# A transformer layer on eight cores: norm statistics from one VectorE sum and two matmuls, in place of eight matmuls

## The chip, the cores and the metric

The kernel runs on all 8 cores of one Trainium2 chip, one sequence of the batch on each; the cores exchange nothing. TensorE (PE in the profile) multiplies matrices, with its weight loads shown apart as PEld. VectorE (DVE) does elementwise work and sums along the free axis. ScalarE (ACT) applies functions. GpSimd (POOL) and SyncE (SP) mostly start transfers here. The time is that of the slowest core in microseconds, as a median of several runs.

## The reference, cut to what matters

```
def rmsnorm(x, g):
    xf = x.astype(jnp.float32)
    y = xf * lax.rsqrt(jnp.mean(xf * xf, axis=-1, keepdims=True) + EPS)
    return (y * g.astype(jnp.float32)).astype(x.dtype)
...
    for _ in range(DEPTH):
        h = modulate(rmsnorm(x, norm1_g), sh1, sc1)
        x = x + 0.5 * g1[:, None, :] * swiglu(h, ffn1_w_gate, ffn1_w_up, ffn1_w_down)
        h = modulate(rmsnorm(x, norm2_g), sh2, sc2)
        x = x + g2[:, None, :] * hybrid_mixer(h, w_in, forget_bias, conv_w, group_norm_g, w_out)
        h = modulate(rmsnorm(x, norm3_g), sh3, sc3)
        x = x + 0.5 * g3[:, None, :] * swiglu(h, ffn2_w_gate, ffn2_w_up, ffn2_w_down)
    return rmsnorm(x, final_g)
```

A core has 4096 positions of 1024 features. `modulate` multiplies by one plus a scale and adds a shift; both come from the conditioning vector by a product with a large matrix. `swiglu` is silu(h Wg) times (h Wu), then times Wd, with 2816 hidden features.

## The kernel before, in words

The sequence is cut into 8 tiles of 512 positions. Features lie on the partitions, so a tile is eight slices (dc 0 to 7) of 128 features by 512 positions. The **first half** of the program runs the first feed-forward block over all tiles, with its gate and up weights resident in SBUF. The **second half** runs the mixer and the second feed-forward block. The change touches the first half only, which takes about the first 1070 us.

Tiles 0 and 1 run interleaved; tiles 2 to 7 run one after the other in `ffn1(i)`, which exists once for each engine: L406 (TensorE), L767 (ScalarE), L1058 (VectorE). A tile's 22 hidden blocks (fc 0 to 21) come in two parts, fc 0 to 11 and fc 12 to 21. For each block TensorE does 8 gate matmuls and 8 up matmuls (L366). ScalarE takes the silu of the gate (`silu`, L748), and VectorE multiplies it with the up result (`gated`, L1020) into one of twelve activation tiles `actT`. After each part TensorE runs eight down groups (`down`, L386), of 12 matmuls each in the first part and 10 in the second. Each group reads all of the part's activation tiles, one per matmul, and VectorE adds it to the residual tile `xb` (L1031). After a product, VectorE may also multiply and add rows of the conditioning product (`ada_row`, L956 and L959), which GpSimd's queue brings in.

Groups take the eight PSUM banks in turn. A group can begin when the one that had its bank eight groups earlier has been read. Every engine runs its instructions in the order written; waits on semaphores order the engines against each other.

**The norms.** A norm's statistics need the sum of squares over 1024 features, for each position. ScalarE squares the eight slices (`square`, L695) into the bf16 tiles `sq0` to `sq7`. TensorE multiplies each by the matrix `mean_b`, which holds 1/1024 everywhere, and adds the eight up in one bank (`norm_stats`, L354). ScalarE makes the inverse root out of it (`rstd`, L711 and L713). VectorE multiplies slice by slice (`nm`, L1004), and ScalarE adds the shift (`h1`, L724, into `hT`; `h2`, L734, into `sq`). Two norms fall into each tile i from 2 on:

- **n2(i-1)**, the norm before the mixer, of the tile just finished. Its squares are taken in blocks 1 to 4, its statistics matmuls follow block 5, `rstd` stands in block 6, and its `nm` and `h2` stand in blocks 7 to 10. GpSimd's queue stores the result to DRAM (L1500). In tile 2 all this lies later (statistics after block 12).
- **n1(i+1)**, the norm before the first feed-forward block, of the next tile. In tiles 3 to 7 its squares are taken in blocks 16 to 19, its statistics follow block 20, and the eight `nm` stand behind the product of block 21 and ahead of the second part's down groups. In tile 2 the statistics follow the fourth down group.

**SyncE's queue** is also one fixed order. In each tile it stores the tile before, loads the eight down weights of the first part, loads the next tile's `xb`, and then loads the eight down weights of the second part. The load of the next `xb` writes over the tile that n2 reads, so it waits for all `nm` of n2:

```
            def load_x(i):
                if i >= 4:
                    sp.wait_ge(d_x1s[i % 2], 16 * (i // 2 - (i % 2 == 0)))
                    sp.wait_ge(v_nm2, 8 * (i - 2))
...
                load_d1(i, 0)
                load_x(i + 1)
                load_d1(i, 1)
```

Of the kernel before, what the change touches and what calls it, by code (L numbers as in the profile page):

```python
# [7 lines left out]
BF16 = mybir.dt.bfloat16  # L8
AF = mybir.ActivationFunctionType
ALU = mybir.AluOpType  # L10

NB = 8
TB = 512
# [67 lines left out]
def build_program():  # L81
# [33 lines left out]
    with ExitStack() as st:  # L115
        base = [nc.sbuf_base + (-nc.sbuf_base) % 64]

        def at(name, off, shape, dt):
            return nc.alloc_sbuf_tensor_at(name, shape, dt, offset=off)
# [42 lines left out]
        o_osb = room(4096)  # L162
        osb = [at(f"osb{k}", o_osb + 2048 * k, [128, TB], F32) for k in range(2)]
        o_sq = room(4096)
        sq = [at(f"sq{k}", (o_sq if k < 4 else o_osb) + 1024 * (k % 4), [128, TB], BF16) for k in range(8)]
        csb = at("csb", o_osb, [128, TB], F32)
        y1 = [at(f"y1{k}", o_sq + 2048 * k, [128, TB], F32) for k in range(2)]
        csq = [at(f"csq{k}", o_sq + 2048 + 1024 * k, [128, TB], BF16) for k in range(2)]
# [58 lines left out]
        d_out = [sem(f"d_out{k}") for k in range(2)]  # L227

        pe_done = sem("pe_done")

        p_const, p_ones = sem("p_const"), sem("p_ones")

# [75 lines left out]
            return d_x[i % 2], 16 * (i // 2 if i % 2 == 0 and i > 0 else 1 if i == 0 else i // 2 - 1)  # L308

        NORMS = norms_in_order()  # L310

        sq_before = {}
        for m, name in enumerate(NORMS):
# [4 lines left out]
        def tensor_program(e):  # L318
# [30 lines left out]
            def norm_stats(kind, i):  # L349
                m = norm_no[(kind, i)]  # L350
                ps = open_group((kind, i), a_ln, m + 1)
                for dc in range(8):
                    pe.wait_ge(a_sq, sq_before[(kind, i)] + dc + 1)
                    mm = e.matmul(ps[:], mean_b[:], sq[dc][:], start=(dc == 0), stop=(dc == 7))  # L354
                close_group(mm, (kind, i))
# [50 lines left out]
            def ffn1(i):  # L406
                for h, (f0, nf) in enumerate(FH):
                    for fc in range(f0, f0 + nf):
                        gate_up(i, fc)
                        if fc == (12 if i == 2 else 5):  # L410
                            norm_stats("n2", i - 1)
                        if fc == 20 and i > 2:
                            norm_stats("n1", i + 1)
                    for dc in range(8):
                        down(i, h, dc)
                        if i == 2 and h == 1 and dc == 3:
                            norm_stats("n1", 3)

# [250 lines left out]
        def scalar_program(e):  # L669
# [95 lines left out]
                h1(2)  # L765

            def ffn1(i):  # L767
                s0, r0, h0 = (8, 13, 16) if i == 2 else (1, 6, 7)
                for fc in range(NFC):
                    silu(i, fc)  # L770
                    if s0 <= fc < s0 + 4:
                        square("n2", i - 1, 2 * (fc - s0))
                        square("n2", i - 1, 2 * (fc - s0) + 1)
                    if fc == r0:
                        rstd("n2", i - 1)
                    if h0 <= fc < h0 + 4:
                        h2(i - 1, 2 * (fc - h0))
                        h2(i - 1, 2 * (fc - h0) + 1)
                    if i > 2 and 16 <= fc <= 19:
                        square("n1", i + 1, 2 * fc - 32)  # L780
                        square("n1", i + 1, 2 * fc - 31)
                if i == 2:
                    for dc in range(8):
                        square("n1", 3, dc)
                rstd("n1", i + 1)
                h1(i + 1)
# [150 lines left out]
        def vector_program(e):  # L937
# [55 lines left out]
            def nm(kind, i, dc):  # L993
# [8 lines left out]
                if dc >= 2:  # L1002
                    dve.wait_ge(h, n - 1)
                e.scalar_tensor_tensor(nt[dc % 2][:], xb[i % 2][:, dc, :], acol[:, l * 8 + dc:l * 8 + dc + 1],  # L1004
                                       r[:], ALU.mult, ALU.mult).then_inc(sem, 1)

            def nt_free(kind, i):

                if kind == "n1":
                    dve.wait_ge(a_h1, 8 * i + 8)  # L1010
                elif kind == "n2":
                    dve.wait_ge(a_h2, 8 * i)
                else:
                    dve.wait_ge(a_h3, 8 * i + 8)
# [41 lines left out]
                            nm("n1", 2, d)  # L1056

            def ffn1(i):  # L1058
                h0 = 16 if i == 2 else 7
                for h, (f0, nf) in enumerate(FH):  # L1060
                    if h == 1:
                        dve.wait_ge(pe_done, G.end[("d1", i, 0, 7)])
                    else:
                        dve.wait_ge(pe_done, G.end[("d1", 0 if i == 2 else i - 1, 1, 7)])
                    for fc in range(f0, f0 + nf):
                        gated(i, fc)
                        if h0 <= fc < h0 + 4:
                            if fc == h0:
                                nt_free("n1", i)
                                dve.wait_ge(v_mods, 3)  # L1070
                            nm("n2", i - 1, 2 * (fc - h0))
                            nm("n2", i - 1, 2 * (fc - h0) + 1)
                    if h == 1 and i > 2:
                        nt_free("n2", i - 1)
                        for dc in range(8):
                            nm("n1", i + 1, dc)
                    for dc in range(8):
                        down(i, h, dc)
                        if i == 2 and h == 1 and dc == 3:
                            nt_free("n2", 1)  # L1080
                            for d in range(8):
                                nm("n1", 3, d)
# [323 lines left out]
        def gpsimd_program(e):  # L1406
# [101 lines left out]
            for q in range(44, 176):  # L1508
                i, fc = ORDER[q]
                for k in rows_at(q):  # L1510
                    if k + NROW < 144:
                        load_row(k + NROW)
                f0 = 17 if i == 2 else 8
                if f0 <= fc < f0 + 4:
                    store_h2(i - 1, 2 * (fc - f0))
                    store_h2(i - 1, 2 * (fc - f0) + 1)
# [129 lines left out]
```

## Time and profile before

| | us |
|---|---|
| median of 3 runs (3026.91 to 3056.63) | 3037.17 |
| the profiled execution, its own time | 3047.15 |
| its span, on the slowest core (core 5) | 3045.6 |
| spans of the eight cores | 3016.0 to 3045.6 |
| PE busy | 2913.0 (96%) |
| ACT busy | 1489.0 (49%) |
| DVE busy | 1126.4 (37%) |

The profile shows one execution, on core 5 unless a row's heading names another. A row of the timeline gives the start, the time that the merged instructions cover, the engine, the line, the operation, output and input, how many were merged, and in brackets how long the engine sat idle before them and what ended that. A matmul is shown with 0.38 us although one follows the other every 0.216 us, since they overlap; so times on TensorE are best read from start to start.

### The profile page before, as it was taken

To read this page: it belongs to the slowest core of one execution; us is meant where nothing else is said; L and a number is where in the kernel's file an instruction comes from. 1 tells how busy PE (TensorE), PEld (TensorE's weight loads), DVE (VectorE), ACT (ScalarE), POOL (GpSimd) and SP (SyncE) were. 2 spreads that over 40 slices of the span, in tenths; PEclk is the share of its full clock that TensorE was granted. 3 is DMA by queue.
4 is the path that set the end of the run, shared out by engine and by line. 5 is a ranking of instruction groups with operands and counts; after the bars stand their busy time and mean duration, and the time that the engine had idled before them with its cause. 6 is when DMAs were issued, how large, how long until landed. Compare 5 with 4: busy or idle time off the path is not lost.

```text
span 3045.6 us, 42955 instructions; the slowest of 8 cores (3016.0 to 3045.6 us)
## 1 busy us (share of the span) xinstructions
PE 2913.0 (96%) x13840; PEld 1252.6 (41%) x13840; DVE 1126.4 (37%) x1832; ACT 1489.0 (49%) x2483; POOL 179.9 (6%) x322
## 2 busy tenths in 40 slices
PE   4999999999999979999999999999999999999997
PEld 2444344444444434444443343344334333433343
DVE  4323333443333344344353343243225222521343
ACT  4112132422323354545546646656774776588631
POOL 1010211111110000000000000000000000000000
PEclk8999789999999979999999999999999999999999
DMA  9484959778576334454363353235226222612253
GB/s 246 104 151 108 215 115 201 148 164 199 123 173 148 116 118 153 125 153 158 110 190 120 100 178 121 92 118 173 78 72 198 89 79 65 199 55 71 85 179 117
DMA packets 109462, 411.45 MB, mean 135 GB/s; under 512 B 14208, under 2 KB 14208, under 8 KB 102400
## 3 DMA queue, kind: packets, MB, share of 16 engines
q1 hardware_dynamic: 86112, 294.37, 31.9%
q0 software_dynamic: 23136, 114.33, 17.7%
q8 instruction: 122, 2.00, 0.3%
q14 instruction: 92, 0.75, 0.1%
HBM read 404.99 MB, written 72.37 MB: 157 GB/s over the span
## 4 chain that ended last, share of the span: by engine, by line
PE 87%; ACT 4%; DMA 3%; issue 3%; DVE 2%; SPq 0%; POOL 0%; DVEq 0%; ACTq 0%; POOLq 0%
PE pb L517 19%; PE pb L366 17%; PE pb L529 10%; PE pb L386 9%; PE pb L579 8%; PE pb L439 5%; PE pb L500 5%; PE pb L627 4%; PE pb L472 4%; PE pb L460 2%; PE pb L354 2%; DMA ada_late<-ada 1%; ACT pt L808 1%; PE pb L445 1%; DVE mod_acc L959 1%
## 5 line engine op out<-in xcount | busy, mean ns | idle before, releaser
L808 ACT ACTIVATE pt<-pb,biasT 128x512 bf16<-128x512 f32 (+3 forms) x1152 | 686.1, 650 | 335.4 <-PE pb L439 224.8
L517 PE MATMUL pb<-hF,wsl 128*128 128x512 bf16 x2816 | 733.4, 383 | 24.8 <-DVE sg L1177 19.9
L517 PEld LDWEIGHTS pb<-hF,wsl 128*128 128x128 bf16 x2816 | 261.6, 98 | 353.7 <-issue 88.9
L748 ACT ACTIVATE sl<-pb 128x512 bf16<-128x512 f32 x176 | 104.4, 594 | 541.9 <-PE pb L366 538.2
L366 PE MATMUL pb<-hT,W1g 128*128 128x512 bf16 x1408 | 347.0, 389 | 4.4 <-ACT hT L724 4.0
L579 PE MATMUL pb<-pt,Vc 128*128 128x512 bf16 (+3 forms) x1152 | 330.9, 367 | 18.4 <-DVE osb L1203 14.0
L529 PE MATMUL pb<-actT,wsl 128*128 128x512 bf16 x1408 | 342.4, 379 | 2.7 <-DVE xb L1192 2.7
L366 PE MATMUL pb<-hT,W1u 128*128 128x512 bf16 x1408 | 343.5, 388 | 0.0
L1177 DVE SCALAR_TENSOR_TENSOR sg<-th,pb 128x512 bf16<-128x512 f32 x176 | 120.9, 687 | 521.3 <-ACT th L867 455.0
L386 PE MATMUL pb<-actT,wd 128*128 128x512 bf16 x1192 | 272.2, 390 | 5.8 <-DVE actT L1020 5.8
L1020 DVE TENSOR_TENSOR actT<-pb,sl 128x512 bf16<-128x512 f32 x154 | 106.4, 691 | 367.4 <-PE pb L366 312.2
L695 ACT ACTIVATE sq<-xb 128x512 bf16<-128x512 f32 x256 | 145.9, 621 | 151.2 <-DMA xb<-xc 47.2
L439 PE MATMUL pb<-qT,KT 64*128 64x512 bf16 (+3 forms) x1152 | 215.7, 371 | 3.9 <-ACT pt L808 3.2
L366 PEld LDWEIGHTS pb<-hT,W1g 128*128 128x128 bf16 x1408 | 140.3, 100 | 178.9 <-issue 39.1
L366 PEld LDWEIGHTS pb<-hT,W1u 128*128 128x128 bf16 x1408 | 140.2, 100 | 173.9 <-issue 30.9
L529 PEld LDWEIGHTS pb<-actT,wsl 128*128 128x128 bf16 x1408 | 133.3, 98 | 160.2 <-issue 17.0
L1192 DVE SCALAR_TENSOR_TENSOR xb<-pb,gcol,xb 128x512 f32<-128x512 f32 x128 | 95.4, 750 | 255.9 <-PE pb L529 255.8
L386 PEld LDWEIGHTS pb<-actT,wd 128*128 128x128 bf16 x1192 | 119.1, 100 | 155.4 <-issue 36.6
L1185 DVE TENSOR_TENSOR actT<-pb,sg 128x512 bf16<-128x512 f32 x176 | 121.6, 691 | 165.5 <-PE pb L517 159.9
L500 PE MATMUL pb<-hT,wsl 128*128 128x512 bf16 x768 | 171.5, 381 | 2.9 <-DMA wsl<-sin 2.9
L1004 DVE SCALAR_TENSOR_TENSOR nt<-xb,acol,rs 128x512 f32<-128x512 f32 x192 | 135.6, 748 | 77.5 <-ACT rs L713 62.0
L439 PEld LDWEIGHTS pb<-qT,KT 64*128 64x128 bf16 x1152 | 55.6, 93 | 248.9 <-issue 248.7
(135 smaller groups left out, 2294.8 us busy)
## 6 DMA issues: line engine op xcount, KB each, us to landing
wsl<-sin SPq DMA_DIRECT2D x88, 512.0 KB, 5.2
wsl<-s2g SPq DMA_DIRECT2D x88, 512.0 KB, 3.7
wsl<-s2u SPq DMA_DIRECT2D x88, 512.0 KB, 3.6
ada_late<-ada POOLq DMA_DIRECT2D x96, 256.0 KB, 7.3
wsl<-s2d SPq DMA_DIRECT2D x64, 384.0 KB, 3.1
wsl<-s2d SPq DMA_DIRECT2D x64, 320.0 KB, 2.9
wd<-s1d SPq DMA_DIRECT2D x48, 384.0 KB, 19.8
wsl<-sout SPq DMA_DIRECT2D x32, 512.0 KB, 4.2
```

Of the source, the lines that this page charges most:

```text
L366: mm = e.matmul(ps[:], W[:, fc, kc, :], hx[:, kc, :], start=(kc == 0), stop=(kc == 7))
L386: mm = e.matmul(ps[:], dv[:, j, :], act_tile(i, j), start=(j == 0), stop=(j == nf - 1))
L439: mm = e.matmul(both[half][:, n0:TB], KT[b0:b0 + 64, pr, kb * 128:(kb + 1) * 128], qT[b0:b0 + 64, pr, n0:TB], start=True, stop=(dq < 0))
L472: mm = e.matmul(ps[:], wv[:, kc, s_ * 128:(s_ + 1) * 128], hT[:, kc, :], start=(kc == 0), stop=(kc == 7))
L500: mm = e.matmul(ps[:], wv[:, kc, (cc % 2) * 128:(cc % 2 + 1) * 128], hT[:, kc, :], start=(kc == 0), stop=(kc == 7))
L517: mm = e.matmul(ps[:], wv[:, kc, (fc % 2) * 128:(fc % 2 + 1) * 128], hF[:, kc, :], start=(kc == 0), stop=(kc == 7))
L529: mm = e.matmul(ps[:], dv[:, j, :], actT[:, j, :], start=(j == 0), stop=(j == nf - 1))
L579: mm = e.matmul(po[:, n0:TB], Vc[:, kb, pr, c0:c0 + 128], pt[(2 * s + half) % 6][:, n0:TB], start=(kb == 0), stop=(kb == nkb - 1))
L627: mm = e.matmul(ps[:], wv[:, kc, (dc % 2) * 128:(dc % 2 + 1) * 128], yT[:, kc, :], start=(kc == 0), stop=(kc == 7))
L695: e.activation(sq[dc][:], xb[i % 2][:, dc, :], AF.Square).then_inc(a_sq, 1)
L808: e.activation(pt[(2 * s + half) % 6][:, n0:TB], ps[:, n0:TB], AF.Exp, bias=biasT[:, kb, h:h + 1], scale=0.125).then_inc(a_p, 1)
L1004: e.scalar_tensor_tensor(nt[dc % 2][:], xb[i % 2][:, dc, :], acol[:, l * 8 + dc:l * 8 + dc + 1], r[:], ALU.mult, ALU.mult).then_inc(sem, 1)
```

## The change

For 11 of the first half's norms the eight statistics matmuls become two. These are n2(1) to n2(6) and n1(4) to n1(8); the list is `SUMMED`. VectorE sums the eight square tiles into one f32 tile with `tensor_reduce`. Its input is `sq_all` seen as [partition, position, slice], so that neighbours in the sum lie 1024 bytes apart. It then writes the sum's bf16 rounding (`sum_hi`) and the remainder (`sum_lo`), and TensorE multiplies these two by `mean_b`. A new semaphore `v_sum` orders the three steps and the matmuls behind them. The sum stands behind the product of block 5 (n2; block 12 in tile 2) or block 20 (n1), where the statistics matmuls stood on TensorE. The matmuls stand later: two blocks later for n2, and for n1 behind the second part's second down group (dc 1). `rstd`, `nm`, `h2` and the stores of n2 move two blocks later in tiles 3 to 7, to blocks 8, 9 to 12, and 10 to 13. In tile 2 only `rstd` moves.

```
+        sq_all = at("sq_all", o_osb, [128, 8, TB], BF16)
+        sq = [sq_all[:, (k + 4) % 8, :] for k in range(8)]
+        sum_hi = at("sum_hi", o_wsl + 15360, [128, TB], BF16)
+        sum_lo = at("sum_lo", o_act + 21504, [128, TB], BF16)
...
+        SUMMED = [name for name in NORMS if name[0] == "n2" and name[1] < NB - 1 or name[0] == "n1" and name[1] > 3]
...
             def norm_stats(kind, i):
                 m = norm_no[(kind, i)]
                 ps = open_group((kind, i), a_ln, m + 1)
+                if (kind, i) in SUMMED:
+                    pe.wait_ge(v_sum, 3 * SUMMED.index((kind, i)) + 3)
+                    e.matmul(ps[:], mean_b[:], sum_hi[:], start=True, stop=False)
+                    mm = e.matmul(ps[:], mean_b[:], sum_lo[:], start=False, stop=True)
+                    close_group(mm, (kind, i))
+                    return
...
-                        if fc == (12 if i == 2 else 5):
+                        if fc == (14 if i == 2 else 7):
                             norm_stats("n2", i - 1)
-                        if fc == 20 and i > 2:
-                            norm_stats("n1", i + 1)
                     for dc in range(8):
                         down(i, h, dc)
+                        if i > 2 and h == 1 and dc == 1:
+                            norm_stats("n1", i + 1)
...
-                s0, r0, h0 = (8, 13, 16) if i == 2 else (1, 6, 7)
+                s0, r0, h0 = (8, 15, 16) if i == 2 else (1, 8, 9)
...
+            def square_sum(kind, i):
+                n = SUMMED.index((kind, i))
+                r = rs[0] if kind == "n1" else rs[1]
+                dve.wait_ge(a_sq, sq_before[(kind, i)] + 8)
+                e.tensor_reduce(r[:], sq_all[:].rearrange("p k t -> p t k"), AXIS.X, ALU.add).then_inc(v_sum, 1)
+                if n > 0:
+                    dve.wait_ge(pe_done, G.end[SUMMED[n - 1]])
+                dve.wait_ge(v_sum, 3 * n + 1)
+                e.tensor_copy(sum_hi[:], r[:]).then_inc(v_sum, 1)
+                dve.wait_ge(v_sum, 3 * n + 2)
+                e.tensor_tensor(sum_lo[:], r[:], sum_hi[:], ALU.subtract).then_inc(v_sum, 1)
...
             def ffn1(i):
-                h0 = 16 if i == 2 else 7
+                h0 = 16 if i == 2 else 9
...
                         gated(i, fc)
+                        if fc == (12 if i == 2 else 5):
+                            square_sum("n2", i - 1)
+                        if fc == 20 and i > 2:
+                            square_sum("n1", i + 1)
...
-                f0 = 17 if i == 2 else 8
+                f0 = 17 if i == 2 else 10
```

Rows of the instruction order follow, first of the kernel before and then of the changed one; the lines of the changed kernel are its own. VectorE, tile 3, from the product of block 20 to the first additions of the down groups (the first row is that product; `mod_acc` rows are the conditioning product). Before:

```order
L1020 TENSOR_TENSOR actT_70<-pb6,sl2_99 128x512
L959 SCALAR_TENSOR_TENSOR mod_acc1_66<-ada_late1_125,scol_145,mod_acc1_66 128x512
L1020 TENSOR_TENSOR actT_70<-pb1,sl0_97 128x512
L959 SCALAR_TENSOR_TENSOR mod_acc1_66<-ada_late2_126,scol_145,mod_acc1_66 128x512
L1004 SCALAR_TENSOR_TENSOR nt0_115<-xb0_67,acol_148,rs0_133 128x512
```

Changed:

```order
L1044 TENSOR_TENSOR actT_70<-pb6,sl2_99 128x512
L971 SCALAR_TENSOR_TENSOR mod_acc1_66<-ada_late1_120,scol_140,mod_acc1_66 128x512
L1023 TENSOR_REDUCE rs0_128<-sq_all_102 128x512
L1027 CAST sum_hi_103<-rs0_128 128x512
L1029 TENSOR_TENSOR sum_lo_104<-rs0_128,sum_hi_103 128x512
L1044 TENSOR_TENSOR actT_70<-pb0,sl0_97 128x512
L971 SCALAR_TENSOR_TENSOR mod_acc1_66<-ada_late2_121,scol_140,mod_acc1_66 128x512
L1016 SCALAR_TENSOR_TENSOR nt0_110<-xb0_67,acol_143,rs0_128 128x512
```

The product of block 21 now has the three instructions of the sum ahead of it.

TensorE, tile 3, the changed kernel from block 21 on (L378 gate and up, L398 down; before, eight rows of L354 stood ahead of the first row):

```order
L378 MATMUL pb7<-hT_69,W1g_43 128x512 x8
L378 MATMUL pb0<-hT_69,W1u_44 128x512 x8
L398 MATMUL pb1<-actT_70,wd10_60 128x512 x10
L398 MATMUL pb2<-actT_70,wd11_61 128x512 x10
L360 MATMUL pb3<-sum_hi_103,mean_b_133 128x512
L361 MATMUL pb3<-sum_lo_104,mean_b_133 128x512
L398 MATMUL pb4<-actT_70,wd12_62 128x512 x10
```

The statistics now lie behind two down groups, and the last of the ten matmuls of the first down group reads the product of block 21.

VectorE, tile 3, the changed kernel from the product of block 10 on (the last row is the first down addition):

```order
L1044 TENSOR_TENSOR actT_70<-pb1,sl1_98 128x512
L971 SCALAR_TENSOR_TENSOR mod_acc0_65<-ada_late4_123,scol_140,mod_acc0_65 128x512
L1016 SCALAR_TENSOR_TENSOR nt0_110<-xb0_67,acol_143,rs1_129 128x512
L1016 SCALAR_TENSOR_TENSOR nt1_111<-xb0_67,acol_143,rs1_129 128x512
L1044 TENSOR_TENSOR actT_70<-pb3,sl2_99 128x512
L1016 SCALAR_TENSOR_TENSOR nt0_110<-xb0_67,acol_143,rs1_129 128x512
L1016 SCALAR_TENSOR_TENSOR nt1_111<-xb0_67,acol_143,rs1_129 128x512
L1055 SCALAR_TENSOR_TENSOR xb1_68<-pb4,gcol_144,xb1_68 128x512
```

Here only six of n2's eight multiplies stand ahead of the first part's down additions; before, all eight did. The last two now follow the product of block 12.

## Rows read from the trace of the kernel before

**Rows 1.** The page, sections 1 and 2: TensorE's busy share, its clock in slices.

```profile
PE 2913.0 (96%) x13840; PEld 1252.6 (41%) x13840; DVE 1126.4 (37%) x1832; ACT 1489.0 (49%) x2483; POOL 179.9 (6%) x322
...
PEclk8999789999999979999999999999999999999999
```

**Rows 2.** The page, section 4: the chain that ended last, by engine.

```profile
PE 87%; ACT 4%; DMA 3%; issue 3%; DVE 2%; SPq 0%; POOL 0%; DVEq 0%; ACTq 0%; POOLq 0%
```

**Rows 3.** TensorE's timeline, tile 4: blocks 20 and 21, statistics, second down groups.

```profile
666.35 1.89 PE L366 MATMUL pb<-hT,W1u 128*128 128x512 bf16 x8
668.08 1.89 PE L354 MATMUL pb<-sq,mean_b 128*128 128x512 bf16 x8
...
671.53 1.89 PE L366 MATMUL pb<-hT,W1u 128*128 128x512 bf16 x8
673.26 17.43 PE L386 MATMUL pb<-actT,wd 128*128 128x512 bf16 x80
```

**Rows 4.** VectorE's timeline, tile 4: product, conditioning row, products of blocks 9 and 11.

```profile
592.50 0.69 DVE L1020 TENSOR_TENSOR actT<-pb,sl 128x512 bf16<-128x512 f32 x1 [2.10 <-PE pb L366]
593.11 0.74 DVE L959 SCALAR_TENSOR_TENSOR mod_acc<-ada_late,scol,mod_acc 128x512 f32<-128x512 f32 x1
...
608.85 0.69 DVE L1020 TENSOR_TENSOR actT<-pb,sl 128x512 bf16<-128x512 f32 x1 [1.40 <-ACT sl L748]
...
617.01 0.69 DVE L1020 TENSOR_TENSOR actT<-pb,sl 128x512 bf16<-128x512 f32 x1 [1.40 <-ACT sl L748]
```

**Rows 5.** TensorE's timeline, tile 4: block 5, its statistics, and the first down groups.

```profile
590.43 1.89 PE L366 MATMUL pb<-hT,W1u 128*128 128x512 bf16 x8
592.16 1.89 PE L354 MATMUL pb<-sq,mean_b 128*128 128x512 bf16 x8
...
614.61 2.54 PE L386 MATMUL pb<-actT,wd 128*128 128x512 bf16 x11
617.85 18.50 PE L386 MATMUL pb<-actT,wd 128*128 128x512 bf16 x85 [0.70 <-DVE actT L1020]
```

**Rows 6.** VectorE's groups by line and shape: count, busy us, mean ns, idle before.

```profile
L1168 DVE TENSOR_TENSOR gsrc<-gsrc,y 128x512 f32<-128x512 f32 x32 | 22.2, 692 | 5.5 <-DVE y L1163 5.5
...
L1145 DVE CAST KT<-pb 128x512 bf16<-128x512 f32 x32 | 19.8, 680 | 0.0
...
L1101 DVE CAST Vc<-pb 128x256 bf16<-128x256 f32 x32 | 13.2, 414 | 0.0
...
L956 DVE TENSOR_SCALAR mod_acc<-ada_late,scol 128x512 f32<-128x512 f32 x12 | 5.7, 477 | 0.0
```

**Rows 7.** The instructions of line 1550 on GpSimd: duration min, median, max in ns.

```profile
L1550 POOL TENSOR_TENSOR csq<-gsrc x32: 1028/1038/1040, 1101.8 to 2764.7; 128x512 bf16<-128x512 f32 x32
```

**Rows 8.** TensorE's timeline on cores 2, 4 and 2: matmuls right behind a stall.

```profile
352.50 20.21 PE L386 MATMUL pb<-actT,wd 128*128 128x512 bf16 x83 [2.49 <-DVE actT L1020]
...
1084.69 3.90 PE L500 MATMUL pb<-hT,wsl 128*128 128x512 bf16 x16 [1.78 <-DMA wsl<-sin]
...
1065.72 5.30 PE L500 MATMUL pb<-hT,wsl 128*128 128x512 bf16 x16 [2.80 <-DMA wsl<-sin]
```

**Rows 9.** Timelines of ScalarE and VectorE behind the statistics of n1(3), tile 2.

```profile
440.06 1.28 ACT L711 ACT_TABLE_LOAD   x1 [3.66 <-PE pb L354]
...
449.12 2.72 DVE L1031 SCALAR_TENSOR_TENSOR xb<-pb,gcol,xb 128x512 f32<-128x512 f32 x4
```

**Rows 10.** SyncE's timeline, tile 4; landing times of the `xb` loads after 500 us.

```profile
615.71 0.33 SPq L1339 DMA_DIRECT2D xb<-xc  x1
618.31 20.11 SPq L1305 DMA_DIRECT2D wd<-s1d  x8
...
DMA to landing us min/median/max: 13.8/17.3/19.7
```

**Rows 11.** The page, section 5: ScalarE's silu and squares.

```profile
L748 ACT ACTIVATE sl<-pb 128x512 bf16<-128x512 f32 x176 | 104.4, 594 | 541.9 <-PE pb L366 538.2
...
L695 ACT ACTIVATE sq<-xb 128x512 bf16<-128x512 f32 x256 | 145.9, 621 | 151.2 <-DMA xb<-xc 47.2
```

More of the change, by code:

```diff
@@ L10 @@
 ALU = mybir.AluOpType
+AXIS = mybir.AxisListType
 NB = 8
@@ L164, in build_program @@
         o_sq = room(4096)
-        sq = [at(f"sq{k}", (o_sq if k < 4 else o_osb) + 1024 * (k % 4), [128, TB], BF16) for k in range(8)]
+        sq_all = at("sq_all", o_osb, [128, 8, TB], BF16)
+        sq = [sq_all[:, (k + 4) % 8, :] for k in range(8)]
+        sum_hi = at("sum_hi", o_wsl + 15360, [128, TB], BF16)
+        sum_lo = at("sum_lo", o_act + 21504, [128, TB], BF16)
         csb = at("csb", o_osb, [128, TB], F32)
@@ L229, in build_program @@
         pe_done = sem("pe_done")
+        v_sum = sem("v_sum")
         p_const, p_ones = sem("p_const"), sem("p_ones")
```

## The prediction

> **What bounds the kernel now.** I read the page first. TensorE is busy 96% of the span, at full clock but for short stretches [rows 1], and makes 87% of the chain that ended last [rows 2]. So a microsecond taken from TensorE is worth a microsecond, if nothing makes it wait. TensorE's timeline gives the unit: a group of eight matmuls steps by 1.727 us (666.35 to 668.08), or 0.216 us each, and one hidden block of 16 takes 3.45 us [rows 3]. The eight statistics matmuls of n1 stand in this stream without a gap, and so do those of n2 [rows 3, 5].
>
> Next the engines beside it. VectorE has one product of 0.69 us in each block, mostly with a conditioning row of 0.74 us, and waits 2 us for TensorE [rows 4]. It looks free for 5 us of extra work. But it works in order, and TensorE needs its products soon at the ends of the two parts: a down group reads all products of its part. In the first part this already shows. The cycle of product, row and two norm multiplies takes (617.01 - 608.85) / 2 = 4.08 us against TensorE's 3.45, so the last product comes at 617.01 and TensorE's twelfth down matmul waits for it [rows 4, 5]. From start to start, 617.85 - 614.61 is 3.24 us for 11 matmuls of 2.37 us: 0.87 us lost, in four tiles alike.
>
> **The change, part by part.** The sum is made against the profiled execution, 3047.15 us with its span of 3045.6; the median of the runs, 3037.2, lies 10 us lower, and I carry the difference over to it.
>
> *Removed:* 11 times six matmuls of 0.216 us [rows 3], **-14.2 us**.
>
> *The sum's own time.* `tensor_reduce` reads 8 x 512 = 4096 elements. From 256 to 512 elements a cast grows by 680 - 414 = 266 ns, so 1.04 ns per element and 0.15 us fixed [rows 6]. That gives 4.27 + 0.15 = 4.42 us. No row reads with a stride of 1024 bytes. Lower bound: the fastest row of 512 elements, 477 ns [rows 6], is 0.64 ns per element, 2.8 us. Upper bound: the slowest of any engine, GpSimd's 1038 ns [rows 7], taken whole as 2.03 ns per element: 8.4 us with the fixed part. I take 4.42, since it has the engine and the one-output-type slope nearest to it. The bf16 rounding costs 0.48 (f32 in SBUF, 477 ns) and the remainder 0.69 [rows 6]. A dependent instruction waits 5.5 / 32 = 0.17 us for the one before [rows 6], twice. In all 5.9 us.
>
> *n1, tiles 3 to 7.* Count from the end of block 20 on TensorE. The product starts 0.34 us later (590.43 + 1.73 = 592.16, product at 592.50) [rows 4, 5], the row 0.61 after that, the sum 0.66 after that: 1.61. It ends at 7.5. The product of block 21 is behind it and ends at 8.15; TensorE resumed 0.15 us after such an end (617.01 + 0.69, then 617.85), so at 8.3. It needs it for the tenth matmul of the first down group, at 3.45 + 9 x 0.216 = 5.4. Before, nothing waited here [rows 3]. **A stall of 2.9 us** in four tiles, 2.2 in tile 7, which has no conditioning rows: +13.8.
>
> *What such a stall does to the clock.* On core 2, behind 2.49 us idle, 83 matmuls took 20.21 us, where 85 took 18.50 on core 5 [rows 5, 8]: at least 1.7 us more. Behind 2.80 us, 16 matmuls took 5.30 against 16 x 0.216 + 0.16 = 3.6: 1.7 more. Behind 1.78 us, 3.90: 0.3 more [rows 8]. The profile's idle is 0.17 short of start to start, so my 2.9 is its 2.7: +1.7 each, and 1.0 for tile 7: +7.8.
>
> *Behind the stall* come the statistics, `rstd`, eight norm multiplies, then the first down addition, which frees the bank of the eighth down group. From table load to the end of the first addition it took 449.12 + 0.75 - 440.06 = 9.8 us [rows 9]; TensorE has five down groups of 2.16, 10.8 us. Hidden, with about 0.7 us to spare; each microsecond beyond would cost one per tile.
>
> *n2.* The sum ends 7.5 us after block 5 and its matmuls can start at 7.7; TensorE is there after two blocks, 6.9. A stall of 0.8 in four tiles, 0.1 in tile 7, and 0 to 1.3 in tile 2 (three conditioning rows there): +3.9. Too short to cost clock.
>
> *n2's multiplies moved.* Only two slow cycles now lie ahead of block 11's product, not three. It ends 0.6 us earlier relative to TensorE: -0.57 in four tiles, -2.3.
>
> *Moved on the queues.* The load of the next `xb` waits for n2's last multiply, which was ready when the first down groups began (load issued at 615.71) [rows 10]. Now it stands behind block 12's product, past the down groups: 6.7 us into the second part, which begins at 617.85 + 18.34 = 636.2. So it is issued 27 us later, at about 642.9 in that count, and the eight down weights of the second part, which were issued at 618 to 638 [rows 10], queue behind it on SyncE. The first squares of n1 come after the silu of block 16: block 20 ends at 668.08, so block 16's gate ends at 652.5, the silu at 653.1. A load lands 13.8 to 19.7 us after issue [rows 10], at 657 to 663. **ScalarE stands 4 to 10 us waiting for `xb`**, where it had 18 us to spare. TensorE is three blocks ahead of the banks that this holds, and ScalarE catches up: a silu and two squares take 594 + 2 x 621 ns less overlap, 1.8 us at most of each 3.45 [rows 11]. The last square follows the landing by 6 us, so up to 18.6 us of landing nothing is late; then each microsecond delays the sum and lengthens the stall by one. The down weights, 8 x 320 KB, must arrive from 35 us into the part; I expect that they do. GpSimd's stores of n2 move too; their tiles are overwritten from block 16 on, three blocks after the last store is issued. Together I take **+4** (0.8 us in each of five tiles).
>
> Sum: -14.2 + 13.8 + 7.8 + 3.9 - 2.3 + 4 = **+13 us**, 0.4%: the profiled execution's 3047 would be 3060, and the median 3050.
>
> **A rule of the skill against the change.** The rows above give only the bounds 2.8 and 8.4 us. The Trainium skill, Vector Engine (DVE) Microarchitecture Reference, section Measured stream behaviour on trn2, has a two-input operation at 1.73 ns per column when one source hops 4 KiB at every element, and a one-input operation that alternates between two regions at full rate. As an estimate from that page, the first would make the sum's 4.42 into 7.2 us and the total +55; the second would leave it. No row here shows either.
>
> **The rivals.**
>
> *The sum pays for every jump (slower).* For it: each of the 4096 reads lies 1024 bytes from the one before, which no row has. Against: the operation has one input and writes only every eighth element. Each microsecond lengthens the n1 stall by one in five tiles and the n2 stall in six, and from a stall of about 2.5 the n2 places lose 1.7 of clock too. At 1.53 ns per element (6.4 us) that is +22 + 9 = +31 more, total 3081; at the upper bound +44 + 11 more, 3105. It decides, to slower by over 1%, from 1.3 to 1.4 ns per element (5.6 to 5.9 us) on. **20%.**
>
> *The moved transfers are late (slower).* For it: 2 MB and 2.5 MB now leave in one burst, beside GpSimd's loads. Landing at 25 us instead of 17 holds the last square 6.3 us too long, in five tiles: +32 - 4, total 3078. Against: in its present place the same load shares the engines too and needs 20 us at most. It decides from a landing of 25 us, or from down weights that come later than 40 us into the part. **10%.**
>
> *The stalls stay under what drops the clock, and the loads hide.* -7.8 - 4: +1, 3038. **20%.**
>
> *VectorE's work is hidden whole (gain).* Only if block 21's product were not behind the sum: -14.2 - 2.3, 3021. The order of instructions speaks against it. **3%.** The change does what it says; that it is not there is no case.
>
> **The numbers.** The forecast has the rest, 47%, at 3050. Its own range is 3035 to 3068: the runs before lie 30 us apart, and a median is good to some 10. The range reaches from 3024 (the sum at its lower bound has no n2 stalls, n1 stalls of 1.3 us and no clock loss, so -14.2 - 2.3 + 5.7, with hidden loads 3026, less a little scatter) into the slow rivals, to 3092. One per cent, 30 us, is about what can be told from no change. Faster: 3%. Slower: most of the first two rivals and a little of the forecast, 27%. Within: 70%.
>
> **What would show it.** `TENSOR_REDUCE` at 4.4 us, or nearer 7. TensorE's wait for `actT` in the first down group of the second part: 2.7 in tiles 3 to 6, half clock behind it. The wait for the statistics matmuls behind block 7: 0.8. ScalarE's squares waiting for the `xb` load in tiles 3 to 7. Idle ahead of the twelfth down matmul of the first part: 0.1 in place of 0.70. By the terms above each of tiles 3 to 6 grows by 3.0 us, tile 7 by 1.5, and tile 2 shrinks by 0.6. I am wrong if the sum is slow, or if a bank or a down weight, not the product, ends TensorE's waits.

## The result: slower by 1.7%, and the profile after

| | before | changed |
|---|---|---|
| median of 4 runs, us | 3046.9 | 3091.76 |
| lowest run, us | 3026.91 | 3078.72 |
| span of the profiled execution, core 5, us | 3045.6 | 3101.7 |
| PE busy, us | 2913.0 | 2922.3 |
| DVE busy, us | 1126.4 | 1213.6 |

The ratio of the changed kernel to the one before is 1.0169, with a 95% interval of 1.0104 to 1.0233. In some runs the cores of one die have a lower clock and take longer (each kernel above had one such run, of over 3290 us, and the medians count it), so the ratios compare only undisturbed runs, and a few experiments below have none. By the ratio the change costs about 51 us (32 to 71).

Lines of the changed kernel's page. The first is TensorE's busy share, the second its clock in slices of the span, the third the chain that ended last. They answer to [rows 1, 2]:

```profile
PE 2922.3 (94%) x13774; PEld 1251.5 (40%) x13774; DVE 1213.6 (39%) x1865; ACT 1492.3 (48%) x2483; POOL 179.9 (6%) x322
...
PEclk8999999999999977999999999999999999999998
...
PE 83%; DVE 5%; DMA 5%; ACT 3%; issue 3%; SPq 0%; DVEq 0%; POOL 0%; ACTq 0%; POOLq 0%
```

TensorE has 66 matmuls fewer in the program and is busy longer, because some of the others ran at a lower clock. VectorE went from 2% of the chain to 5%. Its new instruction is the reason. The rows of the three lines that make the sum, with the shortest, median and longest duration in ns:

```profile
L1023 DVE TENSOR_REDUCE rs<-sq_all x11: 7091/7117/7149, 375.2 to 1051.5; 128x512 f32<-128x4096 bf16 x11
...
L1027 DVE CAST sum_hi<-rs x11: 427/427/428, 382.4 to 1058.7; 128x512 bf16<-128x512 f32 x11
...
L1029 DVE TENSOR_TENSOR sum_lo<-rs,sum_hi x11: 691/692/694, 382.9 to 1059.3; 128x512 bf16<-128x512 f32 x11
```

The reduction takes **7.12 us**, not 4.42. The other two steps are as forecast (0.43 and 0.69).

**The place of n1.** VectorE's timeline at block 20 of tile 4 in the changed kernel, then TensorE's from block 21's up matmuls on:

```profile
663.34 0.69 DVE L1044 TENSOR_TENSOR actT<-pb,sl 128x512 bf16<-128x512 f32 x1 [2.10 <-PE pb L378]
663.95 0.74 DVE L971 SCALAR_TENSOR_TENSOR mod_acc<-ada_late,scol,mod_acc 128x512 f32<-128x512 f32 x1
664.61 7.09 DVE L1023 TENSOR_REDUCE rs<-sq_all 128x512 f32<-128x4096 bf16 x1
671.80 0.43 DVE L1027 CAST sum_hi<-rs 128x512 bf16<-128x512 f32 x1
672.33 0.69 DVE L1029 TENSOR_TENSOR sum_lo<-rs,sum_hi 128x512 bf16<-128x512 f32 x1
672.94 0.69 DVE L1044 TENSOR_TENSOR actT<-pb,sl 128x512 bf16<-128x512 f32 x1
```
```profile
664.73 1.89 PE L378 MATMUL pb<-hT,W1u 128*128 128x512 bf16 x8
666.46 2.11 PE L398 MATMUL pb<-actT,wd 128*128 128x512 bf16 x9
673.77 4.85 PE L398 MATMUL pb<-actT,wd 128*128 128x512 bf16 x11 [5.21 <-DVE actT L1044]
678.42 0.63 PE L360 MATMUL pb<-sum_hi,mean_b 128*128 128x512 bf16 x1
678.85 0.63 PE L361 MATMUL pb<-sum_lo,mean_b 128*128 128x512 bf16 x1
679.27 3.05 PE L398 MATMUL pb<-actT,wd 128*128 128x512 bf16 x13
```

The last product, at 672.94, is that of block 21. Nine down matmuls ran, and the tenth waited for it. From 666.46 to 673.77 is 7.31 us, for nine matmuls of 0.216: 5.4 us lost, where [rows 3] had a closed stream of 80. Behind it, 13 matmuls took 679.27 - 673.77 = 5.50 us in place of 2.81, another 2.7 us. The granted clock is seen by stretches (columns: busy time of PE, PEld, DVE, ACT and POOL with counts, the clock, the transfers' share, GB/s):

```profile
544.00:549.50 5.50, 5.49 (x13) 1.95 (x14) 0.52 (x1) 0.00 (x0) 0.54 (x1) 0.50 0.86 266
549.50:562.00 12.50, 12.50 (x59) 5.71 (x58) 8.72 (x13) 8.07 (x11) 0.00 (x0) 0.99 0.03 10
```

That is the same place in tile 3: 0.50 behind the stall, 1.2 GHz of the 2.4, then full again.

**The place of n2.** TensorE's timeline at the statistics behind block 7, tile 4:

```profile
594.30 0.59 PE L360 MATMUL pb<-sum_hi,mean_b 128*128 128x512 bf16 x1 [3.13 <-DVE sum_lo L1029]
594.68 0.63 PE L361 MATMUL pb<-sum_lo,mean_b 128*128 128x512 bf16 x1
595.10 3.09 PE L378 MATMUL pb<-hT,W1g 128*128 128x512 bf16 x8
598.02 1.89 PE L378 MATMUL pb<-hT,W1u 128*128 128x512 bf16 x8
...
610.11 21.17 PE L398 MATMUL pb<-actT,wd 128*128 128x512 bf16 x96
```

A stall of 3.3 us from start to start, and 10 matmuls in 3.72 us (594.30 to 598.02) in place of 2.16, so 1.6 us of clock. The last line shows the gain: all 96 down matmuls of the first part in one stream, where [rows 5] had 0.87 us lost ahead of the twelfth.

A clean measure runs through all experiments: the **period of a tile**, from the start of the second part's first down group to the same in the next tile. Three such periods lie between tile 3 and tile 6. In the kernel before they are 119.9 us on every core; in the changed one 129.7 (666.46 to 796.18 on core 5). The terms above add up to it: -2.6 for the matmuls, +5.4 and +2.7 at n1, +3.3 and +1.6 at n2, -0.9 in the first part, +9.5 of the 9.8 us seen. From tile 2 to tile 7 core 0 took 600.8 us before and 638.6 after. The n2 stall of tile 2 ahead of that stretch and the n1 stall of tile 7 behind it add some 5.5 us each, so the traces show about 49 us, near the 51 of the ratio.

The clock terms are not the same everywhere. In 5 of the 24 periods (8 cores, three each), all on cores 1 to 4, the period was 126.7 to 127.1. There the same stalls cost less clock. On core 1, tiles 3 and 4, the rows that match those of core 5 are:

```profile
541.20 4.03 PE L398 MATMUL pb<-actT,wd 128*128 128x512 bf16 x11 [5.22 <-DVE actT L1044]
...
590.18 0.38 PE L360 MATMUL pb<-sum_hi,mean_b 128*128 128x512 bf16 x1 [3.14 <-DVE sum_lo L1029]
590.40 0.38 PE L361 MATMUL pb<-sum_lo,mean_b 128*128 128x512 bf16 x1
590.61 1.89 PE L378 MATMUL pb<-hT,W1g 128*128 128x512 bf16 x8
592.34 1.89 PE L378 MATMUL pb<-hT,W1u 128*128 128x512 bf16 x8
```

Behind 5.22 us idle 13 matmuls took 4.30 us (to 545.50), so 1.5 lost and not 2.7. Behind 3.14 us idle ten took 2.16 (590.18 to 592.34), so nothing was lost. What decides between the two is not shown.

### The profile page after: what moved, and what is told of

Its sections match the earlier page's. It is cut to its first block, busy times and chain, and to the rows that moved or that the text cites. A ratio compares the mean times of both kernels' runs of the same rounds, so it can differ in the third digit from the quotient of the medians.

```text
span 3101.7 us, 42812 instructions; the slowest of 8 cores (3065.9 to 3101.7 us)
## 1 busy us (share of the span) xinstructions
PE 2922.3 (94%) x13774; PEld 1251.5 (40%) x13774; DVE 1213.6 (39%) x1865; ACT 1492.3 (48%) x2483; POOL 179.9 (6%) x322
## 4 chain that ended last, share of the span: by engine, by line
PE 83%; DVE 5%; DMA 5%; ACT 3%; issue 3%; SPq 0%; DVEq 0%; POOL 0%; ACTq 0%; POOLq 0%
PE pb L529 19%; PE pb L378 16%; PE pb L541 10%; PE pb L398 8%; PE pb L591 8%; PE pb L451 5%; PE pb L512 5%; PE pb L639 4%; PE pb L484 3%; DVE rs L1023 3%; PE pb L472 2%; DMA wsl<-sin 1%; PE pb L366 1%; DMA ada_late<-ada 1%; ACT pt L820 1%
## 5 line engine op out<-in xcount | busy, mean ns | idle before, releaser
L378 PE MATMUL pb<-hT,W1g 128*128 128x512 bf16 x1408 | 347.1, 389 | 5.9 <-ACT hT L736 5.5
L378 PE MATMUL pb<-hT,W1u 128*128 128x512 bf16 x1408 | 335.7, 382 | 0.0
L398 PE MATMUL pb<-actT,wd 128*128 128x512 bf16 x1192 | 278.5, 394 | 29.5 <-DVE actT L1044 29.0
L707 ACT ACTIVATE sq_all<-xb 128x512 bf16<-128x512 f32 x256 | 146.5, 622 | 165.4 <-DMA xb<-xc 63.2
L378 PEld LDWEIGHTS pb<-hT,W1g 128*128 128x128 bf16 x1408 | 140.7, 101 | 181.5 <-issue 27.2
L378 PEld LDWEIGHTS pb<-hT,W1u 128*128 128x128 bf16 x1408 | 138.7, 98 | 168.6 <-issue 5.5
L398 PEld LDWEIGHTS pb<-actT,wd 128*128 128x128 bf16 x1192 | 120.0, 101 | 182.8 <-issue 56.1
L1213 DVE TENSOR_TENSOR actT<-pb,sg 128x512 bf16<-128x512 f32 x176 | 121.7, 691 | 164.5 <-PE pb L529 156.7
L512 PE MATMUL pb<-hT,wsl 128*128 128x512 bf16 x768 | 179.5, 394 | 4.7 <-DMA wsl<-sin 4.7
```

The costliest lines, as they stand in the source:

```text
L378: mm = e.matmul(ps[:], W[:, fc, kc, :], hx[:, kc, :], start=(kc == 0), stop=(kc == 7))
L398: mm = e.matmul(ps[:], dv[:, j, :], act_tile(i, j), start=(j == 0), stop=(j == nf - 1))
L512: mm = e.matmul(ps[:], wv[:, kc, (cc % 2) * 128:(cc % 2 + 1) * 128], hT[:, kc, :], start=(kc == 0), stop=(kc == 7))
L707: e.activation(sq[dc][:], xb[i % 2][:, dc, :], AF.Square).then_inc(a_sq, 1)
L1213: e.tensor_tensor(actT[:, name[2] - f0, :], ps[:], sg2[n % 2][:], ALU.mult).then_inc(v_act2, 1)
```

## The experiments

Periods are in us. Experiments 1, 2, 3 and 4 have no ratio, and their periods are read on cores 0 to 3.

**1. The same elements, read in their order in memory.** One line differs, and the norms are wrong:

```
-                e.tensor_reduce(r[:], sq_all[:].rearrange("p k t -> p t k"), AXIS.X, ALU.add).then_inc(v_sum, 1)
+                flat = sq_all[:].rearrange("p k t -> p (k t)")
+                e.tensor_reduce(r[:], flat.rearrange("p (t k) -> p t k", k=8), AXIS.X, ALU.add).then_inc(v_sum, 1)
```

> The changed kernel, with one edit: the reduction reads the same 4096 elements in the order in which they lie in memory (eight neighbours to a sum), so its result is not the sum of squares over the eight slices and the norms come out wrong. Count of elements, output and place are the same. Theory (the hop of 1024 bytes at each element costs 2.7 us): the reduction takes 4.4 us in place of 7.12; the tenth down matmul's stall falls from 5.2 to about 2.5, the one before the n2 statistics from 3.1 to 0.4 to 0.8, and the clock loss behind the latter goes; the period of a tile (first down group of the second part to the next one) falls from 129.7 to 122 to 123; the ratio to the kernel before is 1.003 to 1.006. Rival (a reduction of bf16 costs 1.7 ns per element whatever its order): 7.1 us, 129.7, 1.017.

The reduction's row on core 0, and TensorE's first down group of the second part in two tiles on the same core:

```profile
L1024 DVE TENSOR_REDUCE rs<-sq_all x11: 4407/4412/4414, 378.6 to 1008.0; 128x512 f32<-128x4096 bf16 x11
```
```profile
655.17 3.63 PE L398 MATMUL pb<-actT,wd 128*128 128x512 bf16 x11 [2.53 <-DVE actT L1045]
...
776.84 2.53 PE L398 MATMUL pb<-actT,wd 128*128 128x512 bf16 x11 [2.53 <-DVE actT L1045]
```

4.41 us: the order of reading costs the 2.7 us, as nothing else of the instruction was changed. The two stalls are 2.5 and 0.4 us idle, as expected, and the period is mostly 121.7 or 120.0, a little below what I had written (122 to 123). The second pair of rows shows why it has two values: behind the same idle of 2.53 us, eleven matmuls took 3.63 us once and 2.53 the other time. So a stall of 2.5 us costs clock in some tiles and none in others: in tiles 3 to 6 of cores 0 to 3 it cost some in 5 of 16 places.

**2. A hop of 16 bytes in place of 1024.** The eight addends lie 8 elements apart, and the norms are wrong again:

```
+                e.tensor_reduce(r[:].rearrange("p (a t) -> p a t", t=8),
+                                flat.rearrange("p (a j t) -> p a t j", j=8, t=8), AXIS.X, ALU.add).then_inc(v_sum, 1)
```

> The changed kernel, with one edit: the reduction's inner step is 16 bytes (8 elements) in place of 1024, over the same 4096 elements, so the norms come out wrong. If every read that is not a neighbour of the one before pays, whatever the distance, it takes 7.1 us as now; if only far hops pay, 4.4 us; if short hops pay more than far ones, over 7.1 us, up to 10. The period of a tile follows: 129.7, 122 to 123, or up to 136.

```profile
L1024 DVE TENSOR_REDUCE rs<-sq_all x11: 7247/7262/7300, 387.7 to 1087.8; 128x512 f32<-128x4096 bf16 x11
```

7.26 us in this row, which is of core 6, and the period 129.7 on core 2. A near hop costs a little more than a far one; the far hop's reduction takes 7.12. Of the three steps tried (2, 16 and 1024 bytes) only the one to the neighbour is fast. Steps between 2 and 16 bytes were not tried.

**3. The moves alone.** All norms have eight statistics matmuls again, at the changed places, with no sum:

```
-                if (kind, i) in SUMMED:
...
-                        if fc == (12 if i == 2 else 5):
-                            square_sum("n2", i - 1)
-                        if fc == 20 and i > 2:
-                            square_sum("n1", i + 1)
```

> The changed kernel with its moves alone: all norms have their eight statistics matmuls again, at the changed places (behind block 7, behind the second down group), with rstd, multiplies, stores and the xb load where the change put them, and no sum on VectorE. My theory: the moves cost nothing and shorten the first part's stall by 0.87 to 0.2 us: period 119.1 to 119.3 against 119.9 before, ratio 0.998 to 1.000, although ScalarE waits 2 to 6 us for xb in blocks 16 and 17. Rival (the late xb load and the down weights behind it reach TensorE): period above 121, ratio above 1.005, with TensorE waiting for a bank, a down weight or a square.

The period is 119.3 on core 3, and on core 0 in two of three. ScalarE's waits on core 0 between 450 and 1050 us (total, count, longest), then TensorE's for down weights, on core 0 between 300 and 1120 and on core 1 between 450 and 1050:

```profile
ACT sq_all L701 <- DMA xb<-xc: 4.7, 2, 3.4
```
```profile
PE pb L392 <- DMA wd<-s1d: 0.3, 1, 0.3
...
PE pb L392 <- DMA wd<-s1d: 5.3, 4, 2.3
```

ScalarE does wait for the late `xb`, and TensorE does not wait for its squares in these tiles. Of the down weights 0.3 us reach TensorE on core 0, but 5.3 us on core 1 and 3.4 on core 2, where periods of 120.8 to 121.8 show up. So the moves gain 0.6 us a tile, where I had put +0.8 for the loads, only as long as the down weights are in time, and the rival was right on two of the four cores. Experiments 7 and 9 come back to it.

**4, 8 and 10. The sum spread over the blocks.** Seven additions, each of whole slices, stand behind the products of blocks 1 to 4 (n2) and 16 to 19 (n1). Rounding and remainder follow a block later, and tile 2 is left as before:

```
+            def square_add(kind, i, k):
+                n = SUMMED.index((kind, i))
+                r = rs[0] if kind == "n1" else rs[1]
+                dve.wait_ge(a_sq, sq_before[(kind, i)] + k + 1)
+                if k == 1:
+                    e.tensor_tensor(r[:], sq[0][:], sq[1][:], ALU.add).then_inc(v_sum, 1)
+                elif k > 1:
+                    dve.wait_ge(v_sum, 9 * n + k - 1)
+                    e.tensor_tensor(r[:], r[:], sq[k][:], ALU.add).then_inc(v_sum, 1)
...
+                        for kind, at_fc, m in (("n2", 1, i - 1), ("n1", 16, i + 1)):
+                            if i > 2 and at_fc <= fc < at_fc + 4:
+                                square_add(kind, m, 2 * (fc - at_fc))
+                                square_add(kind, m, 2 * (fc - at_fc) + 1)
```

> A version that keeps the two statistics matmuls and takes the sum out of one long instruction: VectorE adds each pair of squares to the f32 sum behind the product of the block in which ScalarE makes them (seven additions of 128x512 over four blocks, each reading whole slices in order), and the rounding and the remainder follow one block later. Statistics matmuls stand behind block 6 (n2) and block 21 (n1), rstd in block 7, n2's multiplies in blocks 8 to 11. Tile 2 is left as before, so 10 norms have it. Theory (TensorE pays only for what stands between a block's product and its need, and the additions fit in VectorE's 2 us of idle time a block): no stall is added, the first part's 0.87 us stays, period 119.9 - 2.6 = 117.3, ratio 0.995 to 0.998. Rival (more work on VectorE makes the products late anyway): stalls in front of down matmuls of over 1 us, period above 119, ratio 1.000 or more.

The period is 117.3 to 117.4 on cores 0 to 3; 117.3 was expected. VectorE's timeline of it, blocks 4 and 5 of a tile on core 0:

```profile
563.54 0.69 DVE L1052 TENSOR_TENSOR actT<-pb,sl 128x512 bf16<-128x512 f32 x1 [1.37 <-PE pb L378]
564.15 0.74 DVE L971 SCALAR_TENSOR_TENSOR mod_acc<-ada_late,scol,mod_acc 128x512 f32<-128x512 f32 x1
564.81 1.48 DVE L1027 TENSOR_TENSOR rs<-rs,sq_all 128x512 f32<-128x512 f32 x2
566.99 0.69 DVE L1052 TENSOR_TENSOR actT<-pb,sl 128x512 bf16<-128x512 f32 x1 [0.70 <-PE pb L378]
```

Product, conditioning row and two additions end at 566.29, and VectorE still waits 0.70 us for TensorE. The work hides, as no piece is longer than the idle time of its block. This version differs from the change in more than the sum: ten norms have it and not eleven, and its statistics matmuls and n2's multiplies stand one block earlier (n1's ahead of the down groups).

The run was repeated for its ratio.

> The spread sum once more, unchanged, for its ratio, since most runs of the first time fell in disturbed states: period 117.3, ratio 0.994 to 0.997 to the kernel before.

Measured: ratio 0.9964, interval 0.9928 to 0.9999; period 117.34 on core 4. A third time, beside experiment 9 on another chip:

> The spread sum as in the first form (n2's multiplies in blocks 8 to 11, xb load ahead of the down weights and issued before the second part), beside the run above on the same chip: period 117.3 on all cores, no wait for down weights, ratio 0.994 to 0.997. If the order of the queue alone made the difference, the run above is 0.6 us a tile faster than this one.

Measured: ratio 0.9957, interval 0.9942 to 0.9973; no wait for down weights, and the period 117.3 to 117.4 on cores 0 to 3, but 117.3 to 119.4 on the other four, so "on all cores" did not come true. **This version is faster than both kernels**, by 0.4% against the one before.

**5 and 6. The two places apart.** In one run only the n1 norms are changed, in the other only n2:

```
+        SUMMED = [name for name in NORMS if name[0] == "n1" and name[1] > 3]
...
+        SUMMED = [name for name in NORMS if name[0] == "n2" and name[1] < NB - 1]
```

> The change for n1 alone (five norms; n2's statistics, rstd, multiplies and stores as before). If the two places add up as the traces say, the period of a tile at full clock is 119.9 - 1.3 + 5.4 + 2.7 = 126.7 (matmuls removed, stall of the tenth down matmul, half clock behind it), with the first part's stall of 0.87 still there. Rival (n1's stall is made by VectorE being late from n2's sum): the stall ahead of the tenth down matmul falls well under 5 us without it.

> The change for n2 alone (six norms; n1's statistics behind block 20 as before). Period at full clock 119.9 - 1.3 + 3.3 + 1.8 - 0.9 = 122.8 (matmuls removed, stall ahead of the statistics, half clock behind it, the first part's stall gone). With the other half run the differences to 119.9 should add up to the 9.8 us of the whole change; if they don't, the two places act on one another.

Each was run once and has no ratio: 3070.61 us for n1 alone and 3056.44 for n2 alone, where the kernel before mostly had 3028 to 3067 on the same chip. n1 alone: periods of 125.4 to 127.1, mostly 126.1 to 126.6, with TensorE's stall at 5.21 us idle as in the whole change. n2 alone: 122.7 to 122.8 on cores 5 and 7, and up to 128.8 elsewhere (on core 6, which waited 4.1 us for down weights). The differences to 119.9 are about 6.5 and 2.9, together 9.4 of 9.8. So the places add up, and n1's stall does not come from a VectorE still late from n2. Core 4 of the second run also shows something that the whole change hides. TensorE waited on it between 450 and 1100 us (total, count, longest) for:

```profile
PE pb L360 <- DVE sum_lo L1029: 15.1, 5, 3.2
PE pb L398 <- DMA wd<-s1d: 6.0, 4, 2.1
```

The down weights behind the `xb` load now come late. In the changed kernel no core waits for one in that time: its n1 stalls give them some 5 us more a tile. That this is the reason was not tested by itself.

**7. The spread sum, n2's multiplies as late as in the change.** Against the version of experiment 4; VectorE's place and the stores move in the same way:

```
-                s0, r0, h0 = (8, 13, 16) if i == 2 else (1, 7, 8)
+                s0, r0, h0 = (8, 13, 16) if i == 2 else (1, 8, 9)
...
```

> The spread sum (pairs added as they are made), and besides n2's rstd, multiplies and stores one block later still, in blocks 8, 9 to 12, and 10 to 13, as in the change. The moves alone took the period from 119.9 to 119.3; with the spread sum's 117.3 that makes 116.7, so ratio 0.993 to 0.996. Rival (ScalarE's wait for the late xb load now delays the additions, which follow the squares in blocks 16 to 19, and with them the products): period 117.5 or more, with a stall at the first down group of the second part.

Ratio 0.9968, interval 0.9937 to 0.9999, where 0.993 to 0.996 was expected: no better than the form with the earlier multiplies. The period is 116.7 in some tiles and up to 122.2 in others. TensorE on core 4, its waits between 450 and 1100 us, and two rows of its timeline:

```profile
PE pb L398 <- DMA wd<-s1d: 7.6, 4, 2.6
```
```profile
542.13 10.95 PE L398 MATMUL pb<-actT,wd 128*128 128x512 bf16 x50 [2.61 <-DMA wd<-s1d]
...
664.31 8.79 PE L398 MATMUL pb<-actT,wd 128*128 128x512 bf16 x40 [2.26 <-DMA wd<-s1d]
```

My rival for this run put the delay on ScalarE's squares. It was the down weights: TensorE waited for them on six of the eight cores, 1.4 to 7.6 us on each between 450 and 1050 us. No clock was lost behind the 2.61 and the 2.26 us idle of these rows (50 matmuls in 10.79 us to the next row, 40 in 8.63).

**9. The down weights ahead of the `xb` load.** Against the version of experiment 7:

```
-                load_x(i + 1)
                 load_d1(i, 1)
+                load_x(i + 1)
```

> The spread sum with n2's multiplies one block later (as the run before it), and SyncE's queue put in another order: the eight down weights of the second part ahead of the next xb load in place of behind it. On core 4 of that run TensorE waited 7.6 us in four places for down weights; they had been queued behind the 2 MB of xb, which waits for n2's last multiply. Theory (the queue's order makes them late): the waits for down weights go, the period is 116.7 in all of tiles 3 to 6 on all cores, and the ratio to the kernel before is 0.991 to 0.995. Rival (the transfer engines are full in that stretch, whatever the order): waits for down weights or, in their place, waits of ScalarE for xb that reach TensorE; periods of 117.5 to 120 on some cores as before, ratio 0.996.

The waits for down weights are gone from all eight cores, and the period is 116.7 to 116.8 on cores 0 to 3 but for one of 117.7 on core 2. The place in the queue made them late, not full transfer engines. That one period shows a piece of the rival. ScalarE waits for the `xb` load, which is now the last in the queue, and the last squares and the sum come late. Rows of core 2, ScalarE and then TensorE:

```profile
877.26 1.15 ACT L707 ACTIVATE sq_all<-xb 128x512 bf16<-128x512 f32 x2 [7.32 <-DMA xb<-xc]
```
```profile
889.05 0.38 PE L360 MATMUL pb<-sum_hi,mean_b 128*128 128x512 bf16 x1 [0.87 <-DVE sum_lo L1037]
```

The ratio is 0.9968, interval 0.9953 to 0.9983, and misses the 0.991 to 0.995 expected; the form beside it on the same chip had 0.9957. In the profiled execution cores 4 and 5 had a mean clock of 0.968 and 0.970 and needed 120.2 to 121.5 us a tile without a wait. On core 4 the granted clock was 0.81 from 602.53 to 606.73, and eight matmuls took 2.10 us there (602.53 to 604.63) in place of 1.73. Whether this form draws that lower clock or only met it is open. A gain of 0.6 us in a few tiles, 0.1% in all, cannot be told apart at these intervals.

## Why the prediction was wrong

The forecast was no change that can be told (+13 us, 0.4%), and the kernel became 1.7% slower. The time fell on the upper end of the range, where the rival "the sum pays for every jump" lay, and it was this rival that came. Step by step:

| term | forecast | measured |
|---|---|---|
| `tensor_reduce`, us | 4.42 | **7.12** |
| rounding, remainder, us | 0.48, 0.69 | 0.43, 0.69 |
| gap before a dependent instruction, us | 0.17 | 0.10 |
| a statistics matmul removed, us | 0.216 | 0.216 |
| n1 stall, tiles 3 to 6, us | 2.9 | 5.4 |
| clock behind it, us | 1.7 | 2.7 (1.3 to 1.5 in 5 of 32 places) |
| n2 stall, tiles 3 to 6, us | 0.8 | 3.3 |
| clock behind it, us | 0 | 1.6 (none in 6 of 32 places) |
| first part's stall, us | -0.57 | -0.87 |
| moved transfers, a tile, us | +0.8 | 0, hidden |

- **The step that failed** is "the sum's own time". I took the slope of 1.04 ns per element from casts that read neighbours, though I had noted that no row reads with a stride. Experiment 1 shows that this slope holds for a reduction that reads in order (4.41 us), and the changed kernel beside it that the jumps of 1024 bytes cost 0.66 ns more per element. The bounds of 2.8 to 8.4 us did hold it.
- **The stalls were placed rightly** and are short by just the missing 2.7 us: 2.9 + 2.7 = 5.6 against 5.4, 0.8 + 2.7 = 3.5 against 3.3. Most of the rest is the smaller gap. Block 21's product ended the one wait and `sum_lo` the other, as said.
- **The clock behind a stall** is the second term that was off. I took 1.7 us as its full price from stalls of 2.5 to 2.8. Behind 5.2 us idle it is mostly 2.7, and behind 3.1 mostly 1.6. Near 2.5 it is 1.7, less or nothing. With the sum at the forecast's own 4.4 us (experiment 1) a tile grew by 0.1 to 1.8 us and not by 3.0. So both this term, in most tiles, and the loads would have been too dear there.
- **Tile 2** was given a stall of 0 to 1.3 us at n2. Core 5 idled 4.00 us there, which the longer sum explains.
- **The moved transfers** were a right mechanism at the wrong place. ScalarE waited for `xb` as forecast (12.6 us in four waits on core 5 between 500 and 1050 us) without TensorE noticing. The down weights, which I expected in time and which were in the changed kernel, are the ones that reach TensorE, in kernels without the 5 us stall at n1 (experiments 3, 6 and 7).
- **The Trainium skill's rule** gave the better number. Vector Engine (DVE) Microarchitecture Reference, Measured stream behaviour on trn2, has 1.73 ns per column for a two-source operation, one source of which hops 4 KiB at every element. The estimate from it was 7.2 us and +55 in all; measured are 7.12 us and about +51. That the totals lie so close is in part luck, as the estimate kept 4 us for loads that were hidden. The measured reduction has (7.12 - 0.15) / 4096 = 1.70 ns per element. The Trainium skill's remark there, that a one-input operation alternating between two regions keeps the full rate, does not extend to this one, with eight regions. The same section of the Trainium skill says that small steps cost more than large ones; here that is 7.26 against 7.12 us. I gave the rule 20% and should have given it more than half: it was a measurement of such a hop, and my slope was not.

## What to carry to other kernels

Before a reduction takes the place of matmuls, look at whether its innermost step is to the neighbour; if not, count with about two thirds more for each element (as measured for this bf16 sum), or add whole slices instead. An engine with 60% idle time hides only what fits into one gap between two of its due results: the sum as one piece of 8.4 us cost 1.7% here, and in pieces of two additions, for ten of the eleven norms, it gained 0.4%. When a step moves, follow the queue entries behind the one that waits for it: the eight down weights behind the moved load were the ones that came late.

## What the runs showed of the hardware

- `tensor_reduce` of 4096 bf16 elements into 512 f32: 4.41 us with the addends side by side, 7.12 us with 1024 bytes between them, 7.26 us with 16 bytes.
- TensorE's clock behind an idle stretch: no loss behind 0.42 us idle (experiment 1); at 2.53 us a loss in one tile (11 matmuls in 3.63 us) and none in another (2.53 us) of the same core; no loss behind 2.61 and 2.26 us in two places of experiment 7; in tiles 3 to 6 of the changed kernel, behind 3.1 us mostly 1.6 us lost and nothing in 6 of 32 places, behind 5.2 us mostly 2.7 lost and 1.3 to 1.5 in 5 of 32.
- VectorE starts a dependent instruction 0.10 us after the end of the one before when a semaphore orders them, while an independent one started 0.08 us before that end (663.34 + 0.69 against 663.95).
